# The last output product's first slab runs chunk by chunk ahead of the last head's merge

## The chip, the cores and the metric

The kernel runs on one core of a Trainium2 chip. The metric is the device time of one execution in microseconds (us), lower is better. Five engines take part, each with a queue of its own: PE (matmuls and transposes), DVE (vector), ACT (scalar), POOL, and SP, which issues most DMAs. They wait for each other by semaphores.

## The reference

Two transformer blocks over 512 tokens of width 1024. The first has pooling and neighbourhood attention, a mixture of 16 experts and a gate. The second has a gated MLP and then a dilated attention with its output product. Only the end of the second block matters here:

```
alpha = jax.nn.softmax(jnp.stack(lses), axis=0)
o = jnp.sum(alpha[..., None] * jnp.stack(outs), axis=0)     # merge of the groups' outputs
y = o.reshape(bsz, s, B_WIDTH) * jax.nn.silu(z)             # B_WIDTH = 8 heads x 128
return x + gate * (y @ w_out)                               # w_out: 1024 x 1024
```

## The kernel before

Every large product is done in three passes: each float32 operand is split into a high part (rounded to the engine's fp32r type) and a low part (the rest), and hi x hi, lo x hi and hi x lo are added up in one of eight PSUM banks. So weights come in slabs of 128 x 2048 elements (8 KB in each of 128 partitions): SP loads a slab into one of four `raw` places, ACT casts it into `w_hi` (L1484), DVE subtracts to make `w_lo` (L1896). There are two places for split slabs. Both engines keep their split in a fixed place of their own queue, by `split_upto`. The split of slab n waits until slab n - 2 is used up.

The end of the kernel is the merge and the output product. The merge takes the 8 heads (H2) in turn. For head h:

- DVE weighs the head's own rows (`weigh_own`, L2379, 4 operations) and ACT the dilated ones (L1841), one head ahead;
- PE turns the weighed rows in 8 transposes into a bank (key `comb`, L1458), which also adds the two groups. After the transposes of heads 0 to 5 come two or three chunks of the last `z` products, but none after those of heads 6 and 7;
- DVE multiplies the bank by the silu of z into `full` (L2396);
- ACT casts it into `mix_hi` (`BH`, L1858);
- DVE makes the low part `mix_lo` (`BL`, L2398) and counts `f_lo`, which is named split_lo in listings.

Head h is chunk h of the output product's contraction. The output product (`bo`) has two halves of 512 columns, each with two weight slabs: slab 0 for chunks 0 to 3, slab 1 for chunks 4 to 7, of 48 products each. A call of `tm_unit` runs one half. It takes a slab, then the four token tiles t, each with its own bank, then the four chunks, then the three passes. When slab 0 is used up it counts `half_used`, which lets the first slab of the next half be cast. DVE then multiplies each finished bank by the gate and adds it to x (`gated_out`, L2028 and L2031), and SP stores the rows.

On DVE and ACT the splits around this end stand as follows. Slab 0 of the first half is split in the merge's head 0. Slab 1 of the first half and slab 0 of the second are split after the whole loop over heads, behind the operations on head 7:

```
for h in range(2):
    split_upto(min(W_BO[h][1] + 1, len(n_of["W"]) - 1))
    gated_out([("bo", h, t) for t in range(NT)], GATE_B)
```

On PE the loop over heads comes first, then `tm_unit` for half 0 and half 1.

Of the kernel before, what the change touches and what calls it, by code (L numbers as in the profile page):

```python
# [7 lines left out]
P = 128  # L8
# [3 lines left out]
NT = S // P  # L12
# [4 lines left out]
H2, NG, KV2 = 8, 3, 2  # L17
# [68 lines left out]
def bass_kernel(nc, a, out):  # L86
# [9 lines left out]
    with ExitStack() as ctx:  # L96
        base = (nc.sbuf_base + 31) // 32 * 32

        def at(name, kb, shape, dt=F32):
            return nc.alloc_sbuf_tensor_at(name, shape, dt, offset=base + int(kb * 1024))  # L100
# [8 lines left out]
        BH = at("mix_hi", 112, [P, KD, S], F32R)  # L109
        BL = at("mix_lo", 128, [P, KD, S], F32R)  # L110
# [163 lines left out]
        def tm_slabs(w, k0=0, cols=2, c0=0):  # L274
            return [[slab("W", tm_src(w, k0 + 4 * s, c0 + 512 * h)) for s in range(2)] for h in range(cols)]
# [38 lines left out]
        W_BO = tm_slabs(a["b_w_out_2"][0])  # L314
# [208 lines left out]
        def bank(key):  # L523
            return PS[fills[key][3]]
# [6 lines left out]
        def sem(name):  # L531
            return ctx.enter_context(nc.semaphore(name))
# [4 lines left out]
        half_used, e_used = sem("first_slab_used"), sem("expert_slab_used")  # L537
        e_loaded = [sem(f"expert_loaded{i}") for i in range(RING_E)]
        filled = sem("bank_filled")
        f_hi, f_lo = sem("split_hi"), sem("split_lo")  # L540
# [26 lines left out]
        used_by, halves = {}, [0]  # L567
# [34 lines left out]
        def w_hi(w):  # L602
            return PROJ_HI if w == W_PROJ else WHI[w % 2]

        def w_lo(w):
            return PROJ_LO if w == W_PROJ else WLO[w % 2]
# [266 lines left out]
        def _(pe):  # L873
            mm = nc.tensor.matmul
            at_fill = [0]

            def begin(key, ends_next=True):

                if ends_next:
                    ends(key)  # L880
                before_ = fills[key][4]
                if before_ is not None:
                    pe.wait_ge(freed[fills[before_][1]], fills[before_][2])
                return bank(key)

            def ends(key):

                assert order[at_fill[0]] == key, (order[at_fill[0]], key)
                at_fill[0] += 1
# [22 lines left out]
            def slab_ready(w):  # L912
                pe.wait_ge(lo_ready, w + 1)
                return w_hi(w), w_lo(w)
# [11 lines left out]
                    last = mm(b[:, :], lo[:, cols], ah[:, kc, :], start=False, stop=(kc == KD - 1))  # L926
                last.then_inc(filled, 1)

            def tm_unit(ws, keys, ah, al, f0=None, halves=(0, 1), between=None, ahead=None):

                banks = []
                for s in range(2):
                    hi, lo = slab_ready(ws[s])
                    for t in range(NT):
                        if s == 0:
                            banks.append(begin(keys[t], ends_next=False))
                        elif ahead is not None:
                            ahead(t)
                        b = banks[t]
                        for k in range(4):  # L940
                            kc = 4 * halves[s] + k
                            if f0 is not None and t == 0:
                                pe.wait_ge(f_lo, f0(kc))
                            a_hi, a_lo = ah[:, kc, t * P:(t + 1) * P], al[:, kc, t * P:(t + 1) * P]
                            r = slice(k * 512, (k + 1) * 512)
                            first, final = s == 0 and k == 0, s == 1 and k == 3
                            mm(b[:, :], a_hi, hi[:, r], start=first, stop=False)  # L947
                            mm(b[:, :], a_hi, lo[:, r], start=False, stop=False)  # L948
                            last = mm(b[:, :], a_lo, hi[:, r], start=False, stop=final)  # L949
                        if s == 1:  # L950
                            ends(keys[t])
                            last.then_inc(filled, 1)
                    if s == 0:
                        last.then_inc(half_used, 1)
                        if between is not None:
                            between()

            def from_lo(f0):

                return lambda kc: f0 + kc + 1  # L960
# [66 lines left out]
            for k, j in enumerate(HEADS1[2:4], 2):  # L1027
# [3 lines left out]
                    between=lambda: head_squares(("inss", HEADS1[3]), 3, blocks64))  # L1031
# [16 lines left out]
            for i in range(N1 + 1):  # L1048
                if i in (0, 14):
                    ada_cols(i // 14, ACC1)  # L1050
                if i < N1:
                    c, tr, t, kts, n = item1(i)
                    pe.wait_ge(freed["head"], fills[("in", 8 + c)][2])
                    banks = [begin(("a1s", i, x)) for x in range(2)]
# [9 lines left out]
                for x in range(2):  # L1064
                    if i:
                        c, tr, t, kts, n = item1(i - 1)
                        pe.wait_ge(a_nrm, 2 * (i - 1) + x + 1)
                        b = begin(("a1t", i - 1, x))
                        for k in range(len(kts)):
                            last = nc.tensor.transpose(b[:, k * P:(k + 1) * P], SP1[2 * ((i - 1) % 2) + x][:, k * P:(k + 1) * P],  # L1070
                                                       ident)
# [4 lines left out]
                if i:  # L1076
                    pe.wait_ge(freed["act"], fills[("a1t", i - 1, 1)][2])
                    b = begin(("ot1", c), ends_next=False) if tr == 0 else bank(("ot1", c))
                    for k, kt in enumerate(kts):
                        for x in range(2):  # L1080
                            last = mm(b[x * HD1:(x + 1) * HD1, tr * P:(tr + 1) * P],
                                      V1[:, kt, (2 * c + x) * HD1:(2 * c + x + 1) * HD1],
                                      PT1[x][:, k * P:(k + 1) * P], start=(k == 0), stop=(k == len(kts) - 1),
                                      skip_group_check=True)
# [26 lines left out]
            for h in range(2):  # L1111
# [3 lines left out]
                if h == 0:  # L1115
                    pe.wait_ge(s_p, 16)
                    for c in range(2):
                        b = begin(("pt", c))
                        for t in range(NT):
                            last = nc.tensor.transpose(b[:, t * P:(t + 1) * P], PTOK[:, t, c * P:(c + 1) * P], ident)  # L1120
# [5 lines left out]
            for t in range(NT):  # L1126
# [6 lines left out]
                for kc in range(KD):  # L1133
                    part = slice(kc % 4 * 32, (kc % 4 + 1) * 32)
                    last = mm(lg[part, t * P:(t + 1) * P], WR[:, kc, :], XT4[t % 2 * 2 + kc // 4][:, kc % 4 * P:(kc % 4 + 1) * P],
                              start=(kc < 4), stop=(kc >= 4), skip_group_check=True)
# [3 lines left out]
            for t in range(NT):  # L1140
                if t == 0:
                    pe.wait_ge(freed["act"], fills[("logits",)][2])
                last = mm(b[:, t * NE:(t + 1) * NE], LGT[:, t * P:(t + 1) * P], FOLD[:, :], start=True, stop=True)
            last.then_inc(filled, 1)
            pe.wait_ge(f_lo, 18)
            hi, lo = slab_ready(W_PROJ)
# [15 lines left out]
            for t in range(NT):  # L1162
                last = nc.tensor.transpose(b[0:NE, t * P:(t + 1) * P], AFF[:, t, 0:NE], ident)
# [5 lines left out]
            for i, (rows, n) in enumerate(((MASK, 1), (WORK[1], 2))):  # L1169
                pe.wait_ge(k_step, 5 + 16 + n)  # L1170
                for t in range(NT):
                    last = nc.tensor.transpose(b[:, (i * NT + t) * NE:(i * NT + t + 1) * NE], rows[:, t * P:(t + 1) * P],
                                               ident[0:NE, 0:NE])
# [115 lines left out]
            for h in range(2):  # L1289
                tm_unit(W_PGATE[h], [("pgate", h, t) for t in range(NT)], AH, AL, from_lo(18) if h == 0 else None)  # L1290
# [3 lines left out]
            for i in range(2):  # L1294
                b = begin(("ws", i))
                for g in range(4):
                    last = nc.tensor.transpose(b[:, g * P:(g + 1) * P], WS_IN[:, 4 * i + g, :], ident)
# [8 lines left out]
            for g in range(8):  # L1306
# [6 lines left out]
                for c in range(2):  # L1313
                    b = begin(("am", g, c))
                    e0 = g * 256 + c * P
                    for t in range(NT):
                        last = mm(b[:, t * P:(t + 1) * P], VV[:, t, e0:e0 + P], WST[:, g, :], start=True, stop=True)
# [19 lines left out]
            banks = []  # L1337
            for s in range(2):
                hi, lo = slab_ready(W_V12[s])
                for t in range(NT):  # L1340
                    if s == 0:
                        banks.append(begin(("v12", t)))
                    for k in range(4):
                        kc = 4 * s + k
                        a_hi, a_lo = tile_of(BH[:, kc, :], 1, t), tile_of(BL[:, kc, :], 1, t)
                        r = slice(k * 512, (k + 1) * 512)
                        mm(banks[t][:, :], a_hi, hi[:, r], start=(kc == 0), stop=False)
                        mm(banks[t][:, :], a_hi, lo[:, r], start=False, stop=False)
                        last = mm(banks[t][:, :], a_lo, hi[:, r], start=False, stop=(kc == KD - 1))
# [5 lines left out]
            for t in range(NT):  # L1355
                b = begin(("v0", t))
                for c in range(KV2):
                    last = nc.tensor.transpose(b[:, c * P:(c + 1) * P], VF[:, c, t * P:(t + 1) * P], ident)
# [39 lines left out]
            for u in range(NU + 1):  # L1398
                if u < NU:
                    d, t, h, keys, n = pair2(u)  # L1400
                    b = begin(("s", u))
                    for x in range(2):
                        pe.wait_ge(freed["head"], fills[("q2", 2 * d, h + x)][2])
                        for k, (kg, kt) in enumerate(keys if d else keys[:1]):
                            cols = P if d else n
                            last = mm(b[:, x * 256 + k * P:x * 256 + k * P + cols], QB[kg][:, h + x, t * P:(t + 1) * P],  # L1406
                                      K2[:, kg, h // 4, kt * P:kt * P + cols], start=True, stop=True)
# [13 lines left out]
                if u:  # L1421
                    d, t, h, keys, n = pair2(u - 1)
                    pe.wait_ge(a_exp, 32 + 2 * u)
                    b = begin(("t", u - 1))
                    for x in range(2):
                        for k in range(len(keys)):
                            last = nc.tensor.transpose(b[:, x * 256 + k * P:x * 256 + (k + 1) * P],
                                                       SP2[2 * ((u - 1) % 2) + x][:, k * P:(k + 1) * P], ident)
# [3 lines left out]
                if u:  # L1432
                    pe.wait_ge(freed["act"], fills[("t", u - 1)][2])
                    b = begin(("o", u - 1))
                    for x in range(2):
                        for k, (kg, kt) in enumerate(keys):
                            last = mm(b[:, x * P:(x + 1) * P], PT2[(u - 1) % 2][:, x * 256 + k * P:x * 256 + (k + 1) * P],  # L1437
                                      V2[:, kg, kt, (h // 4) * P:(h // 4 + 1) * P], start=(k == 0), stop=(k == len(keys) - 1))
# [10 lines left out]
            for kc in range(4, KD):  # L1449
                chunk_step(("z", 5), kc)  # L1450
            z_step = 0
            for h in range(H2):
                pe.wait_ge(d_own, NT * (h + 1))
                pe.wait_ge(d_dil, NT * (h + 1))
                b = begin(("comb", h))
                for d in range(2):
                    for t in range(NT):
                        last = mm(tile_of(b[:, :], d, t), O2[d][:, h, t, :], ident, is_transpose=True,  # L1458
                                  start=(d == 0 and t == 0), stop=(d == 1), skip_group_check=True)
                last.then_inc(filled, 1)  # L1460
                for _ in range(Z_STEPS[h]):
                    chunk_step(("z", 6 + z_step // KD), z_step % KD)
                    z_step += 1
            for h in range(2):
                tm_unit(W_BO[h], [("bo", h, t) for t in range(NT)], BH, BL, from_lo(66) if h == 0 else None)


        JUNK = at("junk", 197, [P, D])
# [956 lines left out]
```

## Time and profile before

| | us |
|---|---|
| median of 3 runs | 2017.27 |
| lowest and highest | 2017.0, 2019.09 |
| the profiled execution's own time | 2017.61 |
| its span, first to last instruction | 2015.8 |
| PE busy | 1904.5 |
| DVE busy | 831.1 |
| ACT busy | 569.0 |
| mean granted clock of PE | 0.992 |

Times in the rows below are microseconds from the span's start. A timeline row gives start, duration, engine, line, operation, the tile written and those read, the shape, and in brackets the idle time of the engine just before, with what released it. PE is the product itself, whose end is modelled and overlaps the next start: the distance of two starts is what a product costs. The granted clock is a share of full speed: 1.0 is 2.4 GHz, 0.5 is 1.2 GHz.

### The profile page before, as it was taken

The numbers are of one execution on the slowest core, as the hardware profiler recorded it, in microseconds if no ns is written. First come the engines' busy times: TensorE is split into PE (matmuls) and PEld (weight loads), VectorE is DVE, ScalarE is ACT, GpSimd is POOL, SyncE is SP. The second block draws the span as 40 slices with busy tenths as digits, with TensorE's granted clock in tenths as the row PEclk, the third lists the DMA queues.
The fourth block names the chain that finished last, engine by engine and source line by source line (L and its number), as shares of the span: only waits on it lengthen the run. The fifth ranks groups of instructions, "written<-read, shape, count | busy, mean of one in ns | idle before, by whom it ended". The sixth has DMA issues, their size and how long they took to land.

```text
span 2015.8 us, 22450 instructions
## 1 busy us (share of the span) xinstructions
PE 1904.5 (94%) x9037; PEld 1127.4 (56%) x9037; DVE 831.1 (41%) x1275; ACT 569.0 (28%) x901; POOL 36.9 (2%) x40
## 2 busy tenths in 40 slices
PE   7999899999999989899998999999999999999998
PEld 6667533333233323223333377888888778778877
DVE  6886511111111101111110166466566675876544
ACT  5563400000000000000000055443133433246761
POOL 1022000000000000000000000000000000000000
PEclk9999899999999999999999999999999999999999
DMA  8533699999999999999999954545244223211101
GB/s 268 209 100 118 271 383 428 429 427 429 429 427 429 429 428 429 429 428 429 428 428 429 402 197 159 187 151 191 87 167 171 81 86 102 84 42 50 56 22 42
DMA packets 105112, 528.17 MB, mean 262 GB/s; under 512 B 6998, under 2 KB 52884, under 8 KB 80340
## 3 DMA queue, kind: packets, MB, share of 16 engines
q1 hardware_dynamic: 102420, 520.55, 64.4%
q0 software_dynamic: 1008, 3.52, 0.8%
q10 hardware_dynamic: 1616, 3.15, 0.4%
q8 instruction: 49, 0.80, 0.2%
q14 instruction: 19, 0.16, 0.0%
HBM read 524.97 MB, written 2.23 MB: 262 GB/s over the span
## 4 chain that ended last, share of the span: by engine, by line
PE 66%; DMA 22%; DVE 7%; ACT 4%; issue 2%; ACTq 0%; DVEq 0%
DMA w_expert<-in_w_up 21%; PE bank L1219 9%; PE bank L1208 9%; PE bank L947 5%; PE bank L949 5%; PE bank L948 5%; PE bank L924 5%; PE bank L926 5%; PE bank L925 5%; PE bank L1181 3%; DVE full L1991 1%; PE bank L1229 1%; DVE w_lo L1896 1%; PE bank L1437 1%; PE bank L1406 1%
## 5 line engine op out<-in xcount | busy, mean ns | idle before, releaser
L1208 PE MATMUL bank<-w_expert,chosen 128*64 128x512 f32 x2048 | 467.7, 598 | 55.7 <-DMA w_expert<-in_w_up 40.8
L1208 PEld LDWEIGHTS bank<-w_expert,chosen 128*64 128x64 f32 x2048 | 137.6, 136 | 366.7 <-issue 277.5
L2192 DVE TENSOR_TENSOR x_res<-x_res,bank 128x512 f32<-128x512 f32 x136 | 87.1, 683 | 421.9 <-PE bank L1229 401.8
L1219 PE MATMUL bank<-w_expert,hidden_t 128*64 128x512 f32 x1024 | 226.8, 595 | 4.6 <-ACT hidden_t L1686 4.6
L1896 DVE TENSOR_TENSOR w_lo<-raw,w_hi 128x2048 fp32r<-128x2048 f32 x74 | 170.3, 2303 | 125.8 <-ACT w_hi L1484 125.7
L1484 ACT CAST w_hi<-raw 128x2048 fp32r<-128x2048 f32 x74 | 141.0, 1905 | 129.0 <-PE bank L949 122.9
L2214 DVE TENSOR_TENSOR hidden_rows<-gate_silu,bank 128x512 f32<-128x512 f32 x32 | 20.5, 683 | 346.4 <-PE bank L1208 346.4
L924 PE MATMUL bank<-act_hi,w_hi 128*128 128x512 f32 x408 | 161.5, 396 | 1.9 <-DVE q L1982 1.4
L926 PE MATMUL bank<-act_hi,w_lo 128*128 128x512 f32 x408 | 158.9, 389 | 0.0
L925 PE MATMUL bank<-act_lo,w_hi 128*128 128x512 f32 x408 | 158.8, 389 | 0.0
L1219 PEld LDWEIGHTS bank<-w_expert,hidden_t 128*64 128x64 f32 x1024 | 75.6, 137 | 132.5 <-issue 124.1
L1680 ACT ACTIVATE gate_silu<-bank 128x512 f32<-128x512 f32 x32 | 17.4, 595 | 306.1 <-PE bank L1208 306.1
L947 PE MATMUL bank<-w_hi,mix_hi 128*128 128x512 f32 x256 | 101.1, 395 | 0.0
L949 PE MATMUL bank<-w_hi,mix_lo 128*128 128x512 f32 x256 | 99.7, 390 | 0.0
L948 PE MATMUL bank<-w_lo,mix_hi 128*128 128x512 f32 x256 | 99.6, 389 | 0.0
L924 PEld LDWEIGHTS bank<-act_hi,w_hi 128*128 128x128 f32 x408 | 76.6, 188 | 25.2 <-issue 8.4
L947 PE MATMUL bank<-w_hi,act_hi 128*128 128x512 f32 x224 | 88.7, 396 | 0.7 <-DVE act_lo L1959 0.6
L949 PE MATMUL bank<-w_hi,act_lo 128*128 128x512 f32 x224 | 87.2, 389 | 0.0
L948 PE MATMUL bank<-w_lo,act_hi 128*128 128x512 f32 x224 | 87.2, 389 | 0.0
L926 PEld LDWEIGHTS bank<-act_hi,w_lo 128*128 128x128 f32 x408 | 76.6, 188 | 16.2
L925 PEld LDWEIGHTS bank<-act_lo,w_hi 128*128 128x128 f32 x408 | 76.6, 188 | 15.8 <-issue 0.5
L1669 ACT COPY gathered_rows<-bank 128x512 f32<-128x512 f32 x17 | 10.0, 586 | 258.8 <-PE bank L1181 258.8
(326 smaller groups left out, 2563.0 us busy)
## 6 DMA issues: line engine op xcount, KB each, us to landing
w_expert<-in_w_gate SPq DMA_DIRECT2D x64, 2048.0 KB, 39.5
w_expert<-in_w_up SPq DMA_DIRECT2D x64, 2048.0 KB, 37.1
w_expert<-in_w_down SPq DMA_DIRECT2D x64, 2048.0 KB, 39.0
raw<-in_a_w_in SPq DMA_DIRECT2D x24, 1024.0 KB, 6.7
raw<-in_b_w_in SPq DMA_DIRECT2D x16, 1024.0 KB, 5.3
raw<-in_a_ada_w SPq DMA_DIRECT2D x12, 1024.0 KB, 6.7
raw<-in_b_ada_w SPq DMA_DIRECT2D x12, 1024.0 KB, 6.2
raw<-in_kv_ada_w SPq DMA_DIRECT2D x8, 1024.0 KB, 5.5
```

The source lines that it names most:

```text
L924: mm(b[:, :], hi[:, cols], ah[:, kc, :], start=(kc == 0), stop=False)
L925: mm(b[:, :], hi[:, cols], al[:, kc, :], start=False, stop=False)
L926: last = mm(b[:, :], lo[:, cols], ah[:, kc, :], start=False, stop=(kc == KD - 1))
L947: mm(b[:, :], a_hi, hi[:, r], start=first, stop=False)
L948: mm(b[:, :], a_hi, lo[:, r], start=False, stop=False)
L949: last = mm(b[:, :], a_lo, hi[:, r], start=False, stop=final)
L1181: last = mm(PS[5][HALF[x], :], SEL[:, t, :], XNORM[1][:, t, x * 512:(x + 1) * 512], start=(t == 0), stop=(t == NT - 1), skip_group_check=True)
L1208: last = mm(PS[b0 + n][HALF[x], :], XE[:, k % 4, HALF[k // 4]], WE[place][:, c0:c0 + 512], start=(k == 0), stop=(k == KD - 1), skip_group_ ...
L1219: last = mm(PS[4][HALF[x], :], HT[:, 4 * q + k, HALF[half]], WE[place][:, c0:c0 + 512], start=(i == 0 and k == 0), stop=(i == 7 and k == 3 ...
L1484: nc.scalar.copy(w_hi(w)[:, :], RAW[slot(n)][:, :]).then_inc(hi_ready, 1)
L1896: tt(w_lo(w)[:, :], RAW[slot(n_of["W"][w])][:, :], w_hi(w)[:, :].bitcast(F32), ALU.subtract).then_inc(lo_ready, 1)
L2192: tt(part, part, ps[:, :], ALU.add).then_inc(d_add, 1)
```

## The change

`tm_unit` gets a flag `by_chunks`. With it, slab 0 loops over the four chunks outside and over the four token tiles inside, so that all four banks are open at once; each chunk waits for its own head's low part. After slab 0 it calls `between`, and slab 1 follows as before. The body of the merge for one head becomes a function `merged(h)`. The loop over heads ends at head 6, and the transposes of head 7 are given as `between` to the first half. DVE, ACT, SP and POOL have the code of before.

```diff
-            def tm_unit(ws, keys, ah, al, f0=None, halves=(0, 1), between=None, ahead=None):
+            def tm_unit(ws, keys, ah, al, f0=None, halves=(0, 1), between=None, ahead=None, by_chunks=False):
 
                 banks = []
                 for s in range(2):
                     hi, lo = slab_ready(ws[s])
+                    if by_chunks and s == 0:
+                        banks = [begin(key, ends_next=False) for key in keys]
+                        for k in range(4):
+                            pe.wait_ge(f_lo, f0(k))
+                            r = slice(k * 512, (k + 1) * 512)
+                            for t in range(NT):
+                                a_hi, a_lo = ah[:, k, t * P:(t + 1) * P], al[:, k, t * P:(t + 1) * P]
+                                mm(banks[t][:, :], a_hi, hi[:, r], start=(k == 0), stop=False)
+                                mm(banks[t][:, :], a_hi, lo[:, r], start=False, stop=False)
+                                last = mm(banks[t][:, :], a_lo, hi[:, r], start=False, stop=False)
+                        last.then_inc(half_used, 1)
+                        if between is not None:
+                            between()
+                        continue
...
-            for h in range(H2):
+            def merged(h):
+
                 pe.wait_ge(d_own, NT * (h + 1))
...
+            for h in range(H2 - 1):
+                merged(h)
                 for _ in range(Z_STEPS[h]):
                     chunk_step(("z", 6 + z_step // KD), z_step % KD)
                     z_step += 1
             for h in range(2):
-                tm_unit(W_BO[h], [("bo", h, t) for t in range(NT)], BH, BL, from_lo(66) if h == 0 else None)
+                tm_unit(W_BO[h], [("bo", h, t) for t in range(NT)], BH, BL, from_lo(66) if h == 0 else None,
+                        between=(lambda: merged(H2 - 1)) if h == 0 else None, by_chunks=(h == 0))
```

On PE, behind the transposes of head 6, there stood in a row before (the last three rows are the start of slab 0; `o_0` are the own rows, `o_1` the dilated ones, w_lo_ready counts split slabs):

```order
L1458 MATMUL bank<-const_early,o_0_135 128x128 [waits bank_read_by_dve,dilated_rows_weighed,own_rows_weighed]
L1458 MATMUL bank<-const_early,o_0_135 128x128 x3
L1458 MATMUL bank<-const_early,o_1_136 128x128 x4
L947 MATMUL bank<-w_hi_55,mix_hi 128x512 [waits split_lo,bank_read_by_dve,w_lo_ready]
L948 MATMUL bank<-w_lo_57,mix_hi 128x512
L949 MATMUL bank<-w_hi_55,mix_lo 128x512
```

There the changed kernel has the start of slab 0 at once, behind the last two rows of head 6:

```order
L1473 MATMUL bank<-const_early,o_0_135 128x128 x3
L1473 MATMUL bank<-const_early,o_1_136 128x128 x4
L941 MATMUL bank<-w_hi_55,mix_hi 128x512 [waits outputs_copied,bank_read_by_act,split_lo,bank_read_by_dve,w_lo_ready]
L942 MATMUL bank<-w_lo_57,mix_hi 128x512
L943 MATMUL bank<-w_hi_55,mix_lo 128x512
```

The transposes of head 7, with their waits for both weighings, have left this place.

On PE, at the border of slab 0 (`w_hi_55`) and slab 1 (`w_hi_54`), there stood before:

```order
L947 MATMUL bank<-w_hi_55,mix_hi 128x512
L948 MATMUL bank<-w_lo_57,mix_hi 128x512
L949 MATMUL bank<-w_hi_55,mix_lo 128x512
L947 MATMUL bank<-w_hi_54,mix_hi 128x512 [waits split_lo,w_lo_ready]
L948 MATMUL bank<-w_lo_56,mix_hi 128x512
L949 MATMUL bank<-w_hi_54,mix_lo 128x512
```

And now:

```order
L941 MATMUL bank<-w_hi_55,mix_hi 128x512
L942 MATMUL bank<-w_lo_57,mix_hi 128x512
L943 MATMUL bank<-w_hi_55,mix_lo 128x512
L1473 MATMUL bank<-const_early,o_0_135 128x128 [waits bank_read_by_dve,dilated_rows_weighed,own_rows_weighed]
L1473 MATMUL bank<-const_early,o_0_135 128x128 x3
L1473 MATMUL bank<-const_early,o_1_136 128x128 x4
L961 MATMUL bank<-w_hi_54,mix_hi 128x512 [waits split_lo,w_lo_ready]
L962 MATMUL bank<-w_lo_56,mix_hi 128x512
L963 MATMUL bank<-w_hi_54,mix_lo 128x512
```

The eight transposes of head 7 now stand between the last product of slab 0 and the first of slab 1, and that one waits for slab 1's split as it did.

On DVE, at the end of the merge, the order is that of before in both kernels (the line numbers are those of the changed one): head 7's gate and low part, the two splits, then the first output tile.

```order
L2415 TENSOR_TENSOR full_75<-z_silu,bank 128x512
L2417 TENSOR_TENSOR mix_lo<-full_75,mix_hi 128x512
L1915 TENSOR_TENSOR w_lo_56<-raw_50,w_hi_54 128x2048
L1915 TENSOR_TENSOR w_lo_57<-raw_51,w_hi_55 128x2048
L2047 TENSOR_TENSOR square_76<-bank,gate_b 128x512
```

Nothing has moved there. The first of these rows waits for the transposes of head 7.

## Rows read from the trace of the kernel before

**Rows 1.** The page: busy time of PE, share of the span, instructions.

```profile
PE 1904.5 (94%) x9037; PEld 1127.4 (56%) x9037; DVE 831.1 (41%) x1275; ACT 569.0 (28%) x901; POOL 36.9 (2%) x40
```

**Rows 2.** Chain of waits to the end: start us, us, what.

```profile
1966.35 0.88 DVE o L2379 x4
1967.27 1.09 PE bank L1458 x8
...
2011.69 0.24 PE bank L949
2011.95 0.70 DVE square L2028
2012.68 0.69 DVE x_res L2031
```

**Rows 3.** Timeline of PE, heads 6 and 7 and slab 0.

```profile
1964.51 1.10 PE L1458 MATMUL bank<-const_early,o 128*128 128x128 f32 x8 [0.28 <-DVE o L2379]
1967.27 1.09 PE L1458 MATMUL bank<-const_early,o 128*128 128x128 f32 x8 [1.66 <-DVE o L2379]
1968.12 0.48 PE L947 MATMUL bank<-w_hi,mix_hi 128*128 128x512 f32 x1
1968.44 0.39 PE L948 MATMUL bank<-w_lo,mix_hi 128*128 128x512 f32 x1
...
1970.73 0.39 PE L949 MATMUL bank<-w_hi,mix_lo 128*128 128x512 f32 x1
1970.95 0.39 PE L947 MATMUL bank<-w_hi,mix_hi 128*128 128x512 f32 x1
...
1979.11 0.39 PE L947 MATMUL bank<-w_hi,mix_hi 128*128 128x512 f32 x1
```

**Rows 4.** Timeline of DVE and ACT, head 7 and the splits.

```profile
1948.36 2.29 DVE L1896 TENSOR_TENSOR w_lo<-raw,w_hi 128x2048 fp32r<-128x2048 f32 x1 [2.25 <-ACT w_hi L1484]
...
1969.10 0.68 DVE L2396 TENSOR_TENSOR full<-z_silu,bank 128x512 f32<-128x512 f32 x1
...
1969.82 0.62 ACT L1858 CAST mix_hi<-full 128x512 fp32r<-128x512 f32 x1 [1.35 <-DVE full L2396]
...
1970.34 1.91 ACT L1484 CAST w_hi<-raw 128x2048 fp32r<-128x2048 f32 x1
1970.47 0.69 DVE L2398 TENSOR_TENSOR mix_lo<-full,mix_hi 128x512 fp32r<-128x512 f32 x1 [0.69 <-ACT mix_hi L1858]
...
1972.28 2.29 DVE L1896 TENSOR_TENSOR w_lo<-raw,w_hi 128x2048 fp32r<-128x2048 f32 x1 [1.12 <-ACT w_hi L1484]
```

**Rows 5.** Timeline of DVE and ACT, behind slab 0.

```profile
1979.37 1.91 ACT L1484 CAST w_hi<-raw 128x2048 fp32r<-128x2048 f32 x1 [7.12 <-PE bank L949]
...
1981.31 2.29 DVE L1896 TENSOR_TENSOR w_lo<-raw,w_hi 128x2048 fp32r<-128x2048 f32 x1 [6.74 <-ACT w_hi L1484]
1983.52 0.68 DVE L2028 TENSOR_TENSOR square<-bank,gate_b 128x512 f32<-128x512 f32 x1
```

**Rows 6.** Busy time by stretch; the third number from the end is the granted clock.

```profile
1214.00:1218.30 4.30, 0.00 (x0) 0.00 (x0) 3.61 (x10) 3.80 (x9) 0.00 (x0) 1.00 0.00 0
...
1219.10:1222.60 3.50, 3.50 (x19) 3.50 (x18) 1.42 (x4) 2.69 (x5) 0.00 (x0) 0.51 0.00 0
...
1786.17:1788.50 2.33, 0.16 (x1) 0.01 (x1) 2.22 (x2) 1.88 (x2) 0.00 (x0) 1.00 0.00 0
...
1789.10:1792.60 3.50, 3.50 (x10) 2.27 (x10) 2.55 (x5) 0.83 (x2) 0.00 (x0) 0.51 0.00 0
...
1601.40:1608.20 6.80, 6.04 (x25) 5.65 (x25) 5.55 (x12) 5.52 (x11) 0.00 (x0) 0.50 0.01 4
...
1965.60:1967.27 1.67, 0.01 (x2) 0.00 (x1) 1.53 (x6) 1.67 (x6) 0.00 (x0) 1.00 0.00 0
```

**Rows 7.** Timeline of PE, two products at the low clock.

```profile
1606.97 0.63 PE L925 MATMUL bank<-mix_lo,w_hi 128*128 128x512 f32 x1
1607.40 0.63 PE L926 MATMUL bank<-mix_hi,w_lo 128*128 128x512 f32 x1
```

## The prediction

> **What bounds the kernel now.** The page first: the matmul engine (PE) is busy 94% of a span of 2015.8 us [rows 1]. So only the pauses of PE near its end matter, where nothing later can absorb a gain or a loss. The chain of waits says what ends last there [rows 2]: vector engine (DVE) weighing of head 7 up to 1967.2, then its eight transposes, then products without a break up to 2011.9, then two DVE operations on the last output tile, then the store. The timeline of PE shows what the change is about [rows 3]: the transposes of head 6 start at 1964.51, PE then idles 1.66 us for the weighing of head 7, the transposes of head 7 start at 1967.27, and 0.85 us later the 96 products of the first output half begin. Their first 48 (slab 0, mix chunks 0 to 3) need only heads 0 to 3. They take until 1979.11, when slab 1 starts.
>
> The reader should then look beside PE, at DVE and the scalar engine (ACT) during slab 0 [rows 4]. Head 7 is gated by DVE (`full`, 1969.10), copied by ACT (1969.82), and its low part is made by DVE (1970.47). Behind these, in the same two queues, stands the splitting of slab 1's weights: ACT's `w_hi` from 1970.34, DVE's `w_lo` from 1972.28 to 1974.57. PE asks for those weights at 1979.11, so they are 4.5 us early. That slack is hidden in the order of before: head 7's transposes run ahead of slab 0, and slab 0 covers all that follows them.
>
> **The change part by part.**
>
> No product, transpose, copy or DMA is added or removed; DVE, ACT and SP keep their order. Only PE's order changes, in three steps.
>
> 1. Slab 0 moves ahead of head 7's transposes. It no longer waits for the weighing of head 7. It can start 0.85 us after head 6's transposes start (the same step as 1967.27 to 1968.12), at 1964.51 + 0.85 = 1965.36, which is 2.76 us earlier than 1968.12. Its other needs are in place: its weights were split by 1950.7 [rows 4], heads 0 to 3 have their low parts long before, and its four banks were read by then. Gain so far: 2.76 us.
>
> 2. Slab 0 runs chunk by chunk: the same 48 products, but the bank changes after each 3, not after each 12. A change of bank costs nothing in the trace: from 1970.73 to 1970.95 the bank changes and the starts stand 0.22 us apart, as all others do [rows 3]. I take nothing, so slab 0 takes the 10.99 us of before (1968.12 to 1979.11) and ends at 1965.36 + 10.99 = 1976.35. The bound above is the extra start distance between transposes and a product, 0.32 - 0.23 = 0.09 us, twelve times: 1.1 us. It can't gain, since the same products stand back to back already.
>
> 3. Head 7's transposes stand between the slabs, and slab 1 follows. Here a wait is added that the old order hid. The transposes start at 1976.35 and end 1.09 us later, at 1977.4 [rows 3]. DVE has waited for them since 1969.2; queued behind that wait on DVE are head 7's gate, its low part and `w_lo` of slab 1; queued behind head 7's copy on ACT is `w_hi` of slab 1. So all that now runs from 1969.10 to 1974.57 [rows 4] runs after 1977.4: 1974.57 - 1969.10 = 5.47 us. An idle DVE starts within 0.03 us of PE's end (2011.69 + 0.24 = 1.93, DVE at 1.95 [rows 2]). Slab 1's weights are ready at 1977.42 + 5.47 = 1982.89, PE starts slab 1 at about 1982.93. Head 7's low part, for which slab 1 waits at its fourth chunk, is 3.4 us older by then and costs nothing.
>
> Sum without the clock: slab 1 starts at 1982.93 where it started at 1979.11, **3.8 us later**. The 2.76 us of gain are spent: the transposes themselves take 0.85 to 1.1 on PE after slab 0, and 5.5 us of idle PE follow.
>
> What comes behind slab 1's start keeps its distance to it. The second half's first weights (`w_hi` at 1979.37 on `first_slab_used`, `w_lo` at 1981.31 [rows 5]) are released by the end of slab 0, earlier than slab 1's start: ACT makes them right behind `w_hi` of slab 1, DVE its low part from 1982.9 to 1985.2, and the first output tile is there some 2.8 us into slab 1 (before: 1979.11 to 1983.5, with DVE still on `w_lo` until then). After that the chain of waits has products alone up to 2011.9. So nothing later gives back or adds.
>
> 4. The clock. The granted clock falls after a pause of PE [rows 6]: PE idle from 1214.0 to 1218.3, then a clock of 0.51 from 1219.1 to 1222.6; idle from 1786.2 to 1788.5, then 0.51 from 1789.1 to 1792.6; in the stretch 1601.4 to 1608.2 it was 0.50 for 6.8 us. 0.5 is the 1.2 GHz level, 1.0 the 2.4 GHz level. The pause of 1.66 us at 1965.6 of before left it at 1.00. The new pause of 5.5 us is longer than any of these, and I expect the fall. Its price: at the low level product starts stand 0.43 us apart (1606.97, 1607.40 [rows 7]) against 0.227 ((1979.11 - 1968.44) / 47 [rows 3]), so 0.47 of the slow time that lies on products is lost. The nearest row by length is the pause of 4.3 us: 5.1 us from its start to the slow stretch, which lasts 3.4. Laid on the new pause (1977.4), the slow stretch is 1982.5 to 1985.9, of which 3.0 us lie on products: 3.0 x 0.47 = 1.4 us. The shorter pause (2.9 us from start to slow stretch) ends its 3.4 us at 1983.7: 0.8 us on products, 0.4 us lost. With a slow stretch of 6.8 us in either place it is 2.0 to 3.0 us. I take **1.4 us**, and keep 0 and 3.0 as ends.
>
> The Trainium skill, "TensorE: Matmul & The Clock Gate", section "HAM oscillation — how this bites in real kernels", speaks against this change: a wait between bursts of products puts the clock down, and the penalty is the slow time x (1 - 1.2/2.4), a half. By that rule the 3.0 us of slow products would cost 1.5 us, by the starts in the rows 1.4; the rows agree with it as far as they go.
>
> Total: 3.8 + 1.4 = 5.2 us. The profiled execution took 2017.61 us, the median of the runs is 2017.27: the forecast is 2022.8 against the profiled one, and **2022.5** against the median, which I give (+0.26%). About 0.2% (4.0 us) is what a measurement of this kernel can tell from no change.
>
> **The rivals.**
>
> A. The clock stays up. For it: 1.66 us of idle did nothing. Against it: a shorter pause than this one was followed by 0.51 in both places shown. Then 2017.27 + 3.8 = 2021.1, within 0.2% by a hair.
>
> B. Not slower, the other side: slab 1's weights are split while DVE and ACT wait for head 7, so that they are ready by 1976.35. Place: the queues of DVE and ACT between 1969.2 and 1977.4, where both idle. Then PE stops only for head 7's own chain: transposes to 1977.4, then gate, copy and low part 2.06 us (1969.10 to 1971.16 [rows 4]), less the nine products of chunks 4 to 6 (2.05 us), so at most 0.1 us. Slab 1 starts at 1976.35 + 0.85 = 1977.20, 1.9 us earlier than before: 2015.4, -0.09%. It decides from the point at which `w_lo` is made before head 7's gate. Against it: the order on both queues puts the split behind head 7, and an engine takes its queue in order in every row read.
>
> C. The bank changes cost. A price of up to 1.1 us on slab 0 comes on top: 2023.6. The Trainium skill, "TensorE: Matmul & The Clock Gate", section "A second HAM failure mode: psum-queue depth-cycling", tells of a kernel that cycled through banks, paused between groups and lost its clock by it. As a mechanism here: slab 0's 48 products at 0.43 instead of 0.227 us, 9.7 us more, so 2032. The row at 1970.95 shows no pause at a change of bank, so I give all of C little.
>
> D. The slow clock lasts longer (6.8 us, as at 1601.4), or the pause is somewhat longer than 5.5: 3.8 + 3.0, 2024.1.
>
> **How the numbers follow.** Forecast (clock falls, about 3.4 us slow; 2021.5 to 2023.2) 0.60; D 0.17; A 0.13; B 0.03; C 0.05; something unseen around the two slabs, either way, 0.02. The range reaches from A to D with 0.3 us of scatter: 2020.7 to 2024.4; B and the dear end of C are left out. Slower by over 0.2%: the forecast, D and C, less a little for the forecast's lower edge that touches 2021.3, gives 0.80. Faster by over 0.2%: 0.01. Within: 0.19.
>
> **What the profile after would show.** Step 1: slab 0 starts about 0.85 us behind head 6's transposes, without idle time between. Step 2: product starts 0.227 us apart across each third one. Step 3: PE idle for about 5.5 us between head 7's transposes and slab 1, released by DVE's `w_lo`, and in the chain of waits `full`, `mix_hi`, `w_hi`, `w_lo` in this row. Step 4: a granted clock of 0.5 over the first 1 to 3 us of slab 1. From slab 1's start to the end 36.7 us (2015.8 - 1979.1) plus the clock's loss. The prediction is wrong if `w_lo` of slab 1 is made before PE ends slab 0 (then B), or if PE shows a pause there and the time is no longer (then the tail had slack that I didn't see).

## The result and the profile after

The changed kernel takes 2023.39 us (median of 12 runs) against 2018.57 us for the kernel before, run beside it: 1.0027 of it, 95% interval 1.0019 to 1.0034 (the two medians by themselves stand 4.8 us apart, 1.0024). It is slower by a quarter of a per cent, as forecast. The profiled execution has a span of 2021.7 us against 2015.8.

Single executions of one kernel scatter by several us (2015.24 to 2020.89 over the 12 of the kernel before), and much of that arises ahead of the changed place: over the traces of this study the transposes of head 6 start anywhere from 1961.7 to 1968.8 us after the span's start. So I read the changed place from that start on, in each trace, in two pieces: from head 6's transposes to the first product of slab 1, and from there to the end.

The PE timeline of the changed kernel, from head 6's transposes to the first products of slab 1, answers to [rows 3]:

```profile
1964.66 1.09 PE L1473 MATMUL bank<-const_early,o 128*128 128x128 f32 x8 [0.27 <-DVE o L2398]
1965.51 0.48 PE L941 MATMUL bank<-w_hi,mix_hi 128*128 128x512 f32 x1
...
1968.12 0.39 PE L943 MATMUL bank<-w_hi,mix_lo 128*128 128x512 f32 x1
1968.34 0.39 PE L941 MATMUL bank<-w_hi,mix_hi 128*128 128x512 f32 x1
...
1976.28 0.40 PE L943 MATMUL bank<-w_hi,mix_lo 128*128 128x512 f32 x1
1976.51 1.04 PE L1473 MATMUL bank<-const_early,o 128*128 128x128 f32 x8
...
1983.11 0.80 PE L961 MATMUL bank<-w_hi,mix_hi 128*128 128x512 f32 x1 [5.56 <-DVE w_lo L1915]
1983.70 0.63 PE L962 MATMUL bank<-w_lo,mix_hi 128*128 128x512 f32 x1
1984.13 0.63 PE L963 MATMUL bank<-w_hi,mix_lo 128*128 128x512 f32 x1
```

Slab 0 starts 0.85 us after head 6's transposes, and the 1.66 us wait for head 7's weighing is gone. Slab 0 runs at the old pace (1968.12 to 1968.34 is a change of bank). Then PE stands still for 5.56 us, and the bracket names who ends it: DVE's `w_lo`. After the pause, product starts are 0.43 us apart instead of 0.227 (the first one 0.59).

What ran on DVE and ACT during the pause is in the chain of waits (start, duration, what), which answers to [rows 4]:

```profile
1976.67 0.89 PE bank L1473 x8
1977.56 0.02 issue
1977.59 0.70 DVE full L2415
...
1978.31 0.02 ACT mix_hi L1877
...
1978.41 0.42 issue
1978.83 1.90 ACT w_hi L1503
1980.73 0.02 issue
1980.76 2.30 DVE w_lo L1915
1983.06 0.04 issue
1983.11 0.80 PE bank L961
```

(On ACT `mix_hi` starts at 1978.31, 0.52 us ahead of `w_hi`; the chain books most of that as issue.) The same links that stood beside slab 0 before now stand alone on the path: 1983.06 - 1977.59 = 5.47 us.

The third view is the busy time by stretch, third number from the end the granted clock, answering to [rows 6]:

```profile
1977.60:1980.10 2.50, 0.00 (x0) 0.00 (x0) 1.37 (x2) 1.79 (x2) 0.00 (x0) 1.00 0.00 0
1980.10:1983.10 3.00, 0.00 (x0) 0.00 (x0) 2.34 (x2) 2.43 (x2) 0.00 (x0) 0.51 0.00 0
1983.10:1987.00 3.90, 3.89 (x9) 3.13 (x10) 2.15 (x1) 0.00 (x0) 0.00 (x0) 0.50 0.00 0
1987.00:2017.70 30.70, 30.70 (x136) 25.17 (x135) 11.98 (x15) 1.91 (x1) 0.00 (x0) 1.00 0.15 55
```

PE works for 3.9 us at the lower level and does nine products where it does 17 at the higher one. The loss is 1.9 us: from slab 1's start to the end it is 38.59 us (2021.7 - 1983.11) against 36.69 (2015.8 - 1979.11 [rows 3]).

### The profile page after: what moved, and what is told of

It is laid out like the page before. It is cut to its first block, busy times and chain, and to the rows that moved or that the text cites. A ratio compares the mean times of both kernels' runs of the same rounds, so it can differ in the third digit from the quotient of the medians.

```text
span 2021.7 us, 22452 instructions
## 1 busy us (share of the span) xinstructions
PE 1906.8 (94%) x9037; PEld 1127.6 (56%) x9037; DVE 831.5 (41%) x1275; ACT 568.7 (28%) x901; POOL 36.7 (2%) x40
## 4 chain that ended last, share of the span: by engine, by line
PE 66%; DMA 22%; DVE 7%; ACT 4%; issue 1%; ACTq 0%; DVEq 0%
DMA w_expert<-in_w_up 21%; PE bank L1233 9%; PE bank L1222 9%; PE bank L961 5%; PE bank L963 5%; PE bank L962 5%; PE bank L924 5%; PE bank L926 5%; PE bank L925 5%; PE bank L1195 3%; DVE full L2010 1%; DVE w_lo L1915 1%; PE bank L1243 1%; PE bank L1451 1%; PE bank L1420 1%
## 5 line engine op out<-in xcount | busy, mean ns | idle before, releaser
L961 PE MATMUL bank<-w_hi,mix_hi 128*128 128x512 f32 x240 | 95.7, 399 | 5.6 <-DVE w_lo L1915 5.6
L962 PE MATMUL bank<-w_lo,mix_hi 128*128 128x512 f32 x240 | 94.1, 392 | 0.0
L963 PE MATMUL bank<-w_hi,mix_lo 128*128 128x512 f32 x240 | 94.1, 392 | 0.0
```

## The experiments

The theory: (1) the split of slab 1's weights stands behind head 7's operations in the queues of ACT and DVE; head 7's transposes, put at the end of slab 0, start that 5.5 us chain where no work of PE is left to cover it; (2) the pause takes PE's clock down. Main rivals: the cost comes from the chunk order of slab 0, or from the place of the split whatever PE does, or the 1.9 us behind slab 1's start are not the clock.

All kernels in one table (us, from the traces; the ratio to before with its interval is from the timed runs). "To slab 1" is from the start of head 6's transposes to slab 1's first product, "to the end" from there.

| kernel | to slab 1 | to the end | sum | ratio |
|---|---|---|---|---|
| before | 14.60 | 36.69 | 51.29 | 1 |
| changed | 18.45 | 38.59 | 57.04 | 1.0027 (1.0019 to 1.0034) |
| chunks_alone | 14.62 | 36.73 | 51.35 | 0.9998 (0.9989 to 1.0008) |
| tile_order | 18.43 | 38.68 | 57.11 | 1.0028 (1.0018 to 1.0038) |
| before_split_early | 14.62 | 36.73 | 51.35 | 1.0000 (0.9991 to 1.0010) |
| split_early | 12.64 | 37.24 | 49.88 | 0.9988 (0.9979 to 0.9998) |
| whi_early | 17.26 | 39.35 | 56.61 | 1.0028 (1.0018 to 1.0038) |
| filled_pause | 18.46 | 36.85 | 55.31 | 1.0021 (1.0010 to 1.0032) |
| halfway | 13.03 | 36.81 | 49.84 | 0.9990 (0.9982 to 0.9999) |
| quarter | 12.75 | 36.69 | 49.44 | 0.9991 (0.9983 to 1.0000) |

**The two parts of the change apart.** Chunk order alone, head 7's transposes ahead of slab 0 as before (chunks_alone):

```diff
-            for h in range(H2 - 1):
+            for h in range(H2):
                 merged(h)
...
-                        between=(lambda: merged(H2 - 1)) if h == 0 else None, by_chunks=(h == 0))
+                        by_chunks=(h == 0))
```

> The kernel before with slab 0 chunk by chunk, head 7's transposes ahead of it as before; nothing is left out. My theory: neither gain nor loss, since head 7 is turned before slab 0 starts: slab 0 takes 10.99 us, slab 1 starts 14.6 us after head 6's transposes, ratio 1.000. Rival (changes of bank cost): slab 0 takes up to 12.1 us.

And the transposes between the slabs, with slab 0 in the order of before (tile_order):

```diff
-                        between=(lambda: merged(H2 - 1)) if h == 0 else None, by_chunks=(h == 0))
+                        between=(lambda: merged(H2 - 1)) if h == 0 else None)
```

> The changed kernel with slab 0 in the order of before (token tile outside, chunk inside, a change of bank after every 12 products) and head 7's transposes still between the slabs. My theory: the chunk order costs and gives nothing, because heads 0 to 3 are long done: the same pause of 5.5 us, the same time as the changed kernel within 0.1 us up to slab 1's start, 1.0027 of before. Rival (changes of bank cost up to 0.09 us each): slab 0 is up to 1.1 us shorter than in the changed kernel.

The first stays with the kernel before in both pieces within 0.04 us, the second with the changed kernel within 0.1 us. Its waits of PE over the last stretch (who waited for whom: us in total, times, longest) show the same wait:

```profile
PE bank L961 <- DVE w_lo L1915: 5.6, 1, 5.6
```

So the order of the chunks is worth nothing in either direction, and the whole cost comes from where head 7's transposes stand.

**The split out of the chain.** The split of slab 1 goes ahead of head 7's operations, on both engines (split_early):

```diff
                 if h in (3, 6):
                     z_out(6 + h // 6)
+                if h == H2 - 1:
+                    split_upto(W_BO[0][1])
                 act.wait_ge(freed["dve"], fills[("comb", h)][2])
...
+                if h == H2 - 1:
+                    split_upto(W_BO[0][1])
                 b = take(("comb", h))
```

> The changed kernel, with the split of slab 1's weights on ACT and DVE put ahead of head 7's copy and gate instead of behind them; nothing is left out. My theory (the loss is the 5.47 us chain of head 7 and of that split behind the transposes, made into a wait by the order of the two queues, and the low clock that follows the wait): the 5.6 us pause of PE ahead of slab 1 is gone (at most 0.2 us), no slow clock behind it, slab 1 starts 11.84 us after slab 0 (10.99 + 0.85), and the time is 1.9 us under that of before (ratio 0.999). Rival (the loss comes from the place of slab 0 or from its chunk order, whatever the splits do): the time stays at 1.002 to 1.003 of before.

The pause ahead of slab 1 and the low clock behind it are gone, and the kernel is faster than before. The timeline of split_early:

```profile
1975.57 1.03 PE L1473 MATMUL bank<-const_early,o 128*128 128x128 f32 x8
1976.36 0.48 PE L961 MATMUL bank<-w_hi,mix_hi 128*128 128x512 f32 x1
...
1978.27 0.39 PE L963 MATMUL bank<-w_hi,mix_lo 128*128 128x512 f32 x1
1978.77 0.50 PE L961 MATMUL bank<-w_hi,mix_hi 128*128 128x512 f32 x1
```

It wins 1.4 us in the sum of the table and not 1.9. From slab 1's start to the end it takes 37.24 us, 0.55 more than before. Half of that is slab 1's fourth chunk, which waits for head 7's low part: the starts 1978.27 and 1978.77 stand 0.50 us apart, 0.27 more than the usual 0.227. The product after it comes 0.33 us later, 0.1 more, and the first product of slab 1, which now stands behind transposes, takes 0.31 us to the next start, 0.08 more. The last 0.1 us is in no single gap.

The same edit in the kernel before, with PE's order untouched (before_split_early):

> The kernel before with the split of slab 1's weights put ahead of head 7's copy and gate on ACT and DVE (as in the kernel split_early), PE's order as before; nothing is left out. My theory: moving the split is worth nothing by itself, since PE has 10.99 us of slab 0 before it needs either: slab 1 starts 14.6 us after head 6's transposes, ratio 1.000. DVE's gate of head 7 comes some 3.5 us later and is still in time. Rival (the split's place is what made split_early faster, whatever PE's order): 0.999.

It changes nothing: 14.62 and 36.73 us. The place of the split matters only with PE's new order, which rules out the rival that the split's move is a gain of its own.

**One link of the chain.** Only ACT's cast goes ahead; DVE's `w_lo` stays behind head 7 (whi_early, the first two added lines of split_early alone):

> The changed kernel, with only ACT's part of slab 1's split (the cast into w_hi) put ahead of head 7's copy; DVE's part (w_lo) stays behind head 7. Nothing is left out. My theory: DVE's own queue is then the bound: gate, the wait for the copy, low part (2.06 us) and w_lo (2.29 us), 4.35 us behind the end of the transposes instead of 5.5. The pause of PE is 4.4 us, slab 1 starts 2.8 us later than before, and the slow clock still follows: 1.0018 to 1.0025 of before. Rival (ACT's cast alone is what the pause waits for): the pause falls to the 2.1 us of head 7's chain or less. Rival (DVE alone): it stays at 5.5 us.

The wait is 4.36 us, as the sum of the links left on DVE said (4.35), so the start of slab 1 moved as the chain theory has it. Both rivals are out: the pause is neither ACT's cast alone (then at most 2.1 us would be left) nor DVE alone (5.5):

```profile
1986.05 0.80 PE L961 MATMUL bank<-w_hi,mix_hi 128*128 128x512 f32 x1 [4.36 <-DVE w_lo L1917]
```

But the time didn't follow: the ratio, 1.0028, is that of the changed kernel and lies above the range I had given (1.0018 to 1.0025). Its interval covers that whole range, so the timed runs alone don't show a miss. The stretches of whi_early show a part of it in the trace:

```profile
1984.50:1986.00 1.50, 0.00 (x0) 0.00 (x0) 1.50 (x2) 0.36 (x1) 0.00 (x0) 0.51 0.00 0
1986.00:1991.30 5.30, 5.25 (x12) 4.13 (x13) 2.19 (x1) 0.00 (x0) 0.00 (x0) 0.50 0.00 0
```

The shorter pause left 5.3 us of slow clock on products, not 3.9, and from slab 1 to the end it took 39.35 us: 2.7 us lost to the clock instead of 1.9. Of the 1.19 us won on the pause 0.76 went back to the clock in the profiled execution, so it is 0.4 us better than the changed kernel in the sum of the table. (That execution is the longest of its 12, 2027.15 us, because it reached head 6 some 4 us later than the changed kernel's did.) Whether this loss to the clock is typical of its other executions can't be read from one trace.

**The clock alone.** The pause stays, but 22 products whose result is thrown away fill 5.0 us of it (filled_pause):

```diff
+            def filled_pause():
+                merged(H2 - 1)
+                b = begin(("bo", 1, 1), ends_next=False)
+                for _ in range(22):
+                    mm(b[:, :], BH[:, 0, 0:P], BH[:, 1, :], start=True, stop=True)
...
-                        between=(lambda: merged(H2 - 1)) if h == 0 else None, by_chunks=(h == 0))
+                        between=filled_pause if h == 0 else None, by_chunks=(h == 0))
```

> The changed kernel, with 22 extra products of 512 columns on PE behind head 7's transposes, into a bank that nothing uses at that time; their result is thrown away. They fill 22 x 0.227 = 5.0 us of the 5.6 us pause and nothing else changes. My theory: the granted clock stays at 1.0 through slab 1, whose start doesn't move, and from the start of slab 1 to the end the span is the 36.7 us of before and not 38.6: 1.9 us under the changed kernel, 1.0015 to 1.002 of before. Rival (the 1.9 us behind slab 1's start come from something else, such as DVE's split of the next slab beside it): they stay, at 1.0025 to 1.003.

Timeline and stretches of filled_pause:

```profile
1980.24 5.24 PE L1481 MATMUL bank<-mix_hi 128*128 128x512 f32 x22
1986.05 0.50 PE L961 MATMUL bank<-w_hi,mix_hi 128*128 128x512 f32 x1 [0.57 <-DVE w_lo L1921]
1986.39 0.40 PE L962 MATMUL bank<-w_lo,mix_hi 128*128 128x512 f32 x1
```

```profile
1980.50:1986.00 5.50, 4.98 (x22) 3.77 (x21) 3.67 (x4) 4.24 (x3) 0.00 (x0) 1.00 0.00 0
1986.00:1991.00 5.00, 4.95 (x22) 4.11 (x23) 3.58 (x3) 0.00 (x0) 0.00 (x0) 1.00 0.01 3
```

Slab 1 starts where it did in the changed kernel (18.46 against 18.45 us after head 6), the clock stays at 1.00, and from there to the end it takes 36.85 us, 1.74 less. DVE's split of the next slab still runs beside slab 1, until 1988.2, so that isn't what cost the time. The ratio, 1.0021, is a hair above the range I had given, and by the timed runs alone the intervals of filled_pause and of the changed kernel overlap; it is the traces that show that the 1.9 us are the clock's.

**The cover measured.** If the loss is the chain less what PE has left to do, head 7's transposes need only stand early enough. They go behind chunk 1 of slab 0 (halfway) or behind chunk 0 (quarter, with `k == 0`), and the splits stay where they are:

```diff
                                 last = mm(banks[t][:, :], a_lo, hi[:, r], start=False, stop=False)
+                            if k == 1 and between is not None:
+                                between()
                         last.then_inc(half_used, 1)
-                        if between is not None:
-                            between()
```

> The changed kernel with head 7's transposes after chunk 1 of slab 0 instead of after chunk 3; nothing else moves, nothing is left out. 24 products (5.45 us) then stand between the transposes and slab 1. My theory (the pause is the 5.6 us chain behind the transposes less the PE work put behind them): the pause ahead of slab 1 falls from 5.56 to about 0.1 us, the clock stays at 1.0, slab 1 starts 12.8 us after head 6's transposes start (18.45 in the changed kernel, 14.60 in before): 1.8 us under before, ratio 0.999. Rival (the split beside products of slab 0 or the open banks cost something): a pause of more than 0.5 us stays.

> The changed kernel with head 7's transposes after chunk 0 of slab 0; nothing is left out. 36 products (8.2 us) stand between the transposes and slab 1. My theory: no pause at all, head 7's low part long there, slab 1 starts 12.7 us after head 6's transposes start and 36.7 us before the end: 1.9 us under before, ratio 0.999, and no better than the halfway kernel by more than 0.2 us. Rival (the transposes now come before ACT has weighed head 7, so PE waits there): a pause ahead of them of up to 0.5 us.

Timeline of halfway, then of quarter:

```profile
1969.98 1.04 PE L1473 MATMUL bank<-const_early,o 128*128 128x128 f32 x8
...
1974.24 2.29 DVE L1915 TENSOR_TENSOR w_lo<-raw,w_hi 128x2048 fp32r<-128x2048 f32 x1 [1.12 <-ACT w_hi L1503]
...
1976.08 0.39 PE L943 MATMUL bank<-w_hi,mix_lo 128*128 128x512 f32 x1
1976.59 0.50 PE L961 MATMUL bank<-w_hi,mix_hi 128*128 128x512 f32 x1
```

```profile
1967.76 1.04 PE L1473 MATMUL bank<-const_early,o 128*128 128x128 f32 x8
...
1972.02 2.29 DVE L1915 TENSOR_TENSOR w_lo<-raw,w_hi 128x2048 fp32r<-128x2048 f32 x1 [1.12 <-ACT w_hi L1503]
...
1976.81 0.39 PE L961 MATMUL bank<-w_hi,mix_hi 128*128 128x512 f32 x1
```

In halfway the weights are ready 6.55 us after the transposes start (1974.24 + 2.29 - 1969.98), PE has 6.33 us to do from there (0.79 to the first product, and 24 products up to 1976.31), and two product starts at the border, 1976.08 and 1976.59, stand 0.51 us apart: a pause of 0.28 us where I had expected 0.1. I had counted both from the end of the transposes; but the chain starts there, while the products start 0.79 us behind the transposes' start, some 0.25 us earlier. In quarter there is none: the weights are ready at 1974.31, 2.5 us before PE asks at 1976.81. It takes 49.44 us in the sum, 1.85 less than before, which is the 1.66 us of waiting for head 7's weighing and 0.2 us around it. It has no wait for the transposes either, as they come 1.0 us after DVE and ACT have weighed head 7. Quarter is 0.4 us better than halfway in the traces, twice what I had allowed; the timed runs can't tell them apart. Both come out 0.1% under the kernel before (quarter's interval ends at 1.0000), and only the place of one call differs from the change.

## Why the prediction was right

Step by step, in its own order, each measured from the start of head 6's transposes.

- Step 1, slab 0 starts 0.85 us behind head 6's transposes: 1965.51 - 1964.66 = 0.85.
- Step 2, the chunk order costs nothing: slab 0 takes 11.00 us (1965.51 to 1976.51) against 10.99, and chunks_alone and tile_order show it from both sides. With that rival C falls.
- Step 3, the wait: transposes end to `full` to `w_lo`, 5.47 us as summed, the pause 5.56 us against 5.5. Slab 1 starts 3.85 us later relative to head 6 (18.45 - 14.60); the sum said 3.8.
- What follows slab 1's start neither gives back nor adds: filled_pause, with the clock held up, comes within 0.16 us of the 36.69 us of before.
- Step 4, the clock fell. The term was 1.4 us and measured 1.9 (38.59 - 36.69). That the pause takes the clock down was right, and filled_pause shows it; that the size came out near is in part luck. I laid the slow stretch of 3.4 us 5.1 us behind the pause's start, from the row of the 4.3 us pause. Here it began 2.5 us behind it (1977.6 to 1980.1), and lasted 6.8 us, the length that I had given to rival D. The two errors partly cancel, because 3.0 us of it fell on idle time. So what happened is not what the forecast's own line describes (about 3.4 us slow): it is D's length at the earlier place, a case that the prediction priced at 2.0 us and did not choose. D's own price, 3.0 us, was too high.
- The total: 5.75 us in the traces, 0.27% in the timed runs, against a forecast of 5.2 us and 0.26%. In absolute terms the median lies 0.9 us above the forecast, and the kernel before lies 1.3 us higher over 12 runs than over the first three, on which the forecast was built.

Rival A (the clock stays) didn't occur, but filled_pause is that case made by hand: 55.31 us, 4.0 us above before. Rival B was priced at 1.9 us under before; split_early, which builds it, gave 1.4. The term for head 7's own chain was at most 0.1 us and measured 0.37 (0.27 of waiting, 0.1 at the restart). The sum behind it has a slip: it sets the chain's 2.06 us against nine products' 2.05 as if both began at the end of the transposes. `full` starts 1.07 us after the transposes start, but PE's products 0.8 us after, so that the prediction's own times give 1977.4 + 2.06 = 1979.46 against 1977.20 + 2.05 = 1979.25, a wait of 0.2 us.

The Trainium skill, "TensorE: Matmul & The Clock Gate", section "HAM oscillation — how this bites in real kernels", prices a clock-down stretch at half its length. The changed kernel agrees for the part of the stretch in which PE works: of 3.9 us slow, 1.9 lost. The other 3.0 us of the stretch fell on idle time and cost nothing.

## What to carry to other kernels

When an operation on one engine is put behind more of its work, list everything that stands behind its consumer in the other engines' queues, not only its own result. Here moving the transposes could free 1.9 us of PE (quarter), but the weights of the next slab were queued behind what waits for them. Put the moved step where the work left behind it is longer than that chain: counted from the transposes' start the chain was 6.55 us, 6.33 us of PE's work were just short of it, and 9.05 us were enough (1967.76 to 1976.81 in quarter). And price a new pause of PE twice, once for its length and once for the clock behind it.

## What the runs showed of the hardware

A shorter pause can cost more clock than a longer one. Behind 5.56 us of idle PE worked 3.9 us at the low level, behind 4.36 us (whi_early) it worked 5.3 us. In both traces the clock was low for some 6.8 us (1980.1 to 1987.0, 1984.5 to 1991.3), from 2.5 and 2.8 us behind the pause's start on, so the shorter pause left more of the same stretch to products. tile_order repeats the longer pause: 5.55 us idle, low from 1979.8 to 1986.6, 4.0 us of it on products. In the kernel before, a pause of about the same length (4.3 us, 1214.0 to 1218.3 [rows 6]) had left 3.5 us of low clock, begun 5.1 us behind its start. What sets the length and the start of the stretch these runs don't show, so the price of one pause is known only to about 1 us here.
